# Writing weights back to DRAM as bf16 at first use and reloading them from SP in a woven 8-core decoder step

## What was changed

Three DRAM buffers of bf16 (two tensors) are added: `wcb_d` for the 20 items of the layer-1 mixer and `wfb_d` for the 33 items of each layer's MLP. In the first pass of each of these (segment 0), Pool stores every item from the ring to its buffer after it has arrived, and refills the ring's place only when that store has landed. Later passes that run in the slots of layer 1 (mixer passes 4, 6, 7, MLP passes 1, 3, 5, 6, 7) load from the bf16 buffers, by transfers that SP starts; MLP pass 4 and all passes of the layer-0 mixer stay as before. The first four items of MLP passes 1 and 3 also stay with Pool. Some semaphores are merged under shared names.

```diff
+MIX_BY_SP = (4, 6, 7)
+FFN_BY_SP = (1, 3, 5, 6, 7)
...
+def mix_load_sp(K, n, i):
+    target = mix_target(n, i)
+    if target is None or target[0] not in MIX_BY_SP:
+        return
+    n, i = target
+    for last in (C_SLOTS - 2, C_SLOTS - 1):
+        K.sp.wait_ge(K.D["out_wc%d" % (last % 2)], last)
+    K.nc.sync.dma_start(out=K.mring[mix_slot(n, i)], in_=K.wcb_d[i]).then_inc(K.D[mix_sem(n, i)](n, i), 16)
+
+
+def mix_keep_pool(K, n, upto):
+
+    if MIX[n] != ("C", 0):
+        return
+    for i in range(K.kept, min(upto + 1, C_SLOTS)):
+        wait_mix(K, K.pool, n, i)
+        if i >= 2:
+            K.pool.wait_ge(K.D["out_wc%d" % (i % 2)], i - 2)
+        K.nc.gpsimd.dma_start(out=K.wcb_d[i], in_=K.mring[mix_slot(n, i)]).then_inc(K.D["out_wc%d" % (i % 2)](i), 16)
+        K.kept = i + 1
 
 
 def mix_free_pool(K, n, i, signal, *key):
 
+    mix_keep_pool(K, n, i + 1)
+    if mix_target(n, i + MRING) is None or mix_target(n, i + MRING)[0] in MIX_BY_SP:
+        return
     K.pool.wait_ge(signal, *key)
+    if MIX[n] == ("C", 0):
+        K.pool.wait_ge(K.D["out_wc%d" % (i % 2)], i)
     mix_load_pool(K, n, i + MRING)
...
+def ffn_by_sp(n, i):
+    return n in FFN_BY_SP and (FFN[n - 1][0] > 0 or i >= FRING)
...
+def ffn_load_sp(K, n, i):
+    target = ffn_target(n, i)
+    if target is None or not ffn_by_sp(*target):
+        return
+    n, i = target
+    layer = FFN[n][1]
+    first = FFN.index((0, layer))
+    for last in (FFN_ITEMS - 2, FFN_ITEMS - 1):
+        K.sp.wait_ge(K.D["out_wf%d" % (last % 2)], first, last)
+    K.nc.sync.dma_start(out=K.fring[ffn_slot(n, i)], in_=K.wfb_d[layer, i]).then_inc(K.D[ffn_sem(n, i)](n, i), 16)
+
+
+def ffn_keep_pool(K, n, i):
+
+    seg, layer = FFN[n]
+    if seg == 0 and i < FFN_ITEMS:
+        K.pool.wait_ge(K.D[ffn_sem(n, i)], n, i)
+        K.nc.gpsimd.dma_start(out=K.wfb_d[layer, i], in_=K.fring[ffn_slot(n, i)]).then_inc(K.D["out_wf%d" % (i % 2)](n, i), 16)
+
+
+def ffn_free(K, q, n, i, key):
+
+    target = ffn_target(n, i + FRING)
+    by_sp = target is not None and ffn_by_sp(*target)
+    if target is None or by_sp != (q is K.sp):
+        return
+    q.wait_ge(*key)
+    if FFN[n][0] == 0:
+        q.wait_ge(K.D["out_wf%d" % (i % 2)], n, i)
+    (ffn_load_sp if by_sp else ffn_load_pool)(K, n, i + FRING)
...
+def ffn_loads(K, q, n):
     S = K.S
     last = len(spans(FFN[n][0])) - 1
+    keep = q is K.pool
     for f in range(FT):
         yield
+        if keep:
+            ffn_keep_pool(K, n, f)
         if f > 0:
-            K.pool.wait_ge(S["f_up"], n, f - 1, last)
-            ffn_load_pool(K, n, f - 1 + FRING)
+            ffn_free(K, q, n, f - 1, (S["f_up"], n, f - 1, last))
         yield
...
 def c_sp(K, n):
...
     for g, kind, i in c_ticks(seg):
+        for q, last in enumerate(hg_frees(seg)):
+            if kind in "FVQG" and last == (kind, i):
+                mix_free_sp(K, n, 8 * g + q, S["h_ps"], seg, g, kind, i, list(hg_parts(seg, kind, i))[-1])
         if kind == "U":
             u = NSS * g + i
             hgs_store_sp(K, L, u)
             hgs_load_sp(K, L, u + HSLOTS)
         yield
...
+    K.wcb_d, K.wfb_d = scratch("wc_bf", [C_SLOTS, 128, 2048]), scratch("wf_bf", [2, FFN_ITEMS, 128, 2048])
```

More of the change, by code:

```diff
@@ L210, in wait_mix, with mix_sem, mix_target @@
 def wait_mix(K, q, n, i):
-    q.wait_ge(K.D["wmix_in%d" % mix_slot(n, i)], n, i)
+    q.wait_ge(K.D[mix_sem(n, i)], n, i)
 def mix_w(K, n, i):
     return K.mring[mix_slot(n, i)]
-def mix_load_pool(K, n, i):
+MIX_BY_SP = (4, 6, 7)
+FFN_BY_SP = (1, 3, 5, 6, 7)
+def mix_sem(n, i):
+    return ("wmix_sp%d" if n in MIX_BY_SP else "wmix_in%d") % mix_slot(n, i)
+def mix_target(n, i):
     if n + 1 == len(MIX) and i >= mix_count(n):
-        return
+        return None
     while i >= mix_count(n):
@@ L223, in mix_load_pool @@
         if n == len(MIX):
-            return
+            return None
+    return n, i
+def mix_load_pool(K, n, i):
+    target = mix_target(n, i)
+    if target is None or target[0] in MIX_BY_SP:
+        return
+    n, i = target
     kind = MIX[n][0]
@@ L229, in mix_load_pool, with mix_free_sp @@
         src = K.wc_d[i] if i < 16 else K.wo_d[1, i - 16]
-    K.nc.gpsimd.dma_start(out=K.mring[mix_slot(n, i)], in_=src).then_inc(K.D["wmix_in%d" % mix_slot(n, i)](n, i), 16)
+    K.nc.gpsimd.dma_start(out=K.mring[mix_slot(n, i)], in_=src).then_inc(K.D[mix_sem(n, i)](n, i), 16)
+def mix_load_sp(K, n, i):
+    target = mix_target(n, i)
+    if target is None or target[0] not in MIX_BY_SP:
[13 more added lines that the diff above has]
+        K.kept = i + 1
 def mix_free_pool(K, n, i, signal, *key):
+    mix_keep_pool(K, n, i + 1)
+    if mix_target(n, i + MRING) is None or mix_target(n, i + MRING)[0] in MIX_BY_SP:
+        return
     K.pool.wait_ge(signal, *key)
+    if MIX[n] == ("C", 0):
+        K.pool.wait_ge(K.D["out_wc%d" % (i % 2)], i)
     mix_load_pool(K, n, i + MRING)
+def mix_free_sp(K, n, i, signal, *key):
+    if mix_target(n, i + MRING) is None or mix_target(n, i + MRING)[0] not in MIX_BY_SP:
+        return
+    K.sp.wait_ge(signal, *key)
+    mix_load_sp(K, n, i + MRING)
 FFN_ITEMS = FT + 11
@@ L243, in ffn_slot, with ffn_sem, ffn_target @@
     return (FFN_ITEMS * n + i) % FRING
+def ffn_by_sp(n, i):
+    return n in FFN_BY_SP and (FFN[n - 1][0] > 0 or i >= FRING)
+def ffn_sem(n, i):
+    return ("wffn_sp%d" if ffn_by_sp(n, i) else "wffn_in%d") % ffn_slot(n, i)
+def ffn_target(n, i):
+    n, i = (n + 1, i - FFN_ITEMS) if i >= FFN_ITEMS else (n, i)
+    return (n, i) if n < len(FFN) else None
 def ffn_load_pool(K, n, i):
-    if i >= FFN_ITEMS:
-        n, i = n + 1, i - FFN_ITEMS
-    if n == len(FFN):
+    target = ffn_target(n, i)
+    if target is None or ffn_by_sp(*target):
         return
+    n, i = target
     layer = FFN[n][1]
     src = K.wgu_d[layer, i] if i < FT else K.wd_d[layer, i - FT]
-    K.nc.gpsimd.dma_start(out=K.fring[ffn_slot(n, i)], in_=src).then_inc(K.D["wffn_in%d" % ffn_slot(n, i)](n, i), 16)
+    K.nc.gpsimd.dma_start(out=K.fring[ffn_slot(n, i)], in_=src).then_inc(K.D[ffn_sem(n, i)](n, i), 16)
+def ffn_load_sp(K, n, i):
+    target = ffn_target(n, i)
+    if target is None or not ffn_by_sp(*target):
+        return
+    n, i = target
+    layer = FFN[n][1]
[12 more added lines that the diff above has]
+    if target is None or by_sp != (q is K.sp):
+        return
+    q.wait_ge(*key)
+    if FFN[n][0] == 0:
+        q.wait_ge(K.D["out_wf%d" % (i % 2)], n, i)
+    (ffn_load_sp if by_sp else ffn_load_pool)(K, n, i + FRING)
 def x_of(K, seg):
@@ L374, in ffn_pe @@
     for f in range(FT):
-        K.pe.wait_ge(K.D["wffn_in%d" % ffn_slot(n, f)], n, f)
+        K.pe.wait_ge(K.D[ffn_sem(n, f)], n, f)
         w = K.fring[ffn_slot(n, f)].rearrange("p (g k n) -> p g k n", g=2, k=KT)
@@ L403, in ffn_pe @@
                 t = mo * FT + f
-                K.pe.wait_ge(K.D["wffn_in%d" % ffn_slot(n, FT + t // 16)], n, FT + t // 16)
+                K.pe.wait_ge(K.D[ffn_sem(n, FT + t // 16)], n, FT + t // 16)
                 w = K.fring[ffn_slot(n, FT + t // 16)][:, (t % 16) * 128:(t % 16) * 128 + 128]
@@ L541, in ffn_dve @@
         yield
-def ffn_pool(K, n):
+def ffn_loads(K, q, n):
     S = K.S
     last = len(spans(FFN[n][0])) - 1
+    keep = q is K.pool
     for f in range(FT):
         yield
+        if keep:
+            ffn_keep_pool(K, n, f)
         if f > 0:
-            K.pool.wait_ge(S["f_up"], n, f - 1, last)
-            ffn_load_pool(K, n, f - 1 + FRING)
+            ffn_free(K, q, n, f - 1, (S["f_up"], n, f - 1, last))
         yield
-    K.pool.wait_ge(S["f_up"], n, FT - 1, last)
-    ffn_load_pool(K, n, FT - 1 + FRING)
+    if keep:
+        ffn_keep_pool(K, n, FT)
+    ffn_free(K, q, n, FT - 1, (S["f_up"], n, FT - 1, last))
     done = 0
@@ L560, in ffn_pool @@
             for s in range(done, ready):
-                K.pool.wait_ge(S["f_down"], n, mo * (last + 1) + last)
-                ffn_load_pool(K, n, FT + s + FRING)
+                if keep:
+                    ffn_keep_pool(K, n, FT + s + 1)
+                ffn_free(K, q, n, FT + s, (S["f_down"], n, mo * (last + 1) + last))
             done = ready
         yield
+def ffn_pool(K, n):
+    yield from ffn_loads(K, K.pool, n)
 def ffn_sp(K, n):
     seg, layer = FFN[n]
[L569 to L572, removed]
+    for i, tick in enumerate(ffn_loads(K, K.sp, n)):
+        if i == FFN_MAIN and seg == 0:
             K.sp.wait_ge(K.S["f_copy"], "ext2", n, FT - 1)
             K.nc.sync.dma_start(out=K.conv_s[layer], in_=flat(K.F.bufT)).then_inc(K.D["out_conv_s"](layer), 16)
-        if i == 0 and seg == NSEG - 1:
+        if i == FFN_MAIN and seg == NSEG - 1:
             K.sp.wait_ge(K.S["f_copy"], "tails", n, FT - 1)
-            K.nc.sync.dma_start(out=K.conv_p[layer], in_=flat(K.tails[:, layer])).then_inc(K.D["out_conv_p"](layer), 16)
+            K.nc.sync.dma_start(out=K.conv_p[layer], in_=flat(K.tails[:, layer])).then_inc(K.D["out_ret_p"]("conv_p", layer), 16)
         yield
```

(54 more changed lines are left out.)

## What the kernel has to compute

```python
for layer in range(2):
    h = rmsnorm(x, norm_mix[layer])
    if layer == 0:                       # "A"
        u, q, k, v, g = split(h @ w_in_ab)          # 1024 x 2560
        x = x + concat(glu(gelu(s5(u))), silu(g) * norm(retention(q, k, v))) @ w_out_ab
    else:                                # "C"
        q, f, i, g = split(h @ w_in_c)              # 1024 x 4096
        x = x + (norm(hgrn(q, f, i)) * silu(g)) @ w_out_c
    h = rmsnorm(x, norm_ffn[layer])
    gate = causal_conv3(h @ w_gate[layer])          # 1024 x 2816
    x = x + (silu(gate) * (h @ w_up[layer])) @ w_down[layer]
y = rmsnorm(x, norm_final)
```

## Baseline

| | |
|---|---|
| median of the timed runs | 2446.42 us |
| profiled execution's time | 2439.93 us |
| its span, slowest core | 2437.8 us (cores 2403.5 to 2437.8) |
| busy share PE / DVE / ACT / POOL | 81% / 50% / 45% / 22% |
| software queue (Pool) | 58176 packets, 211.84 MB |
| hardware queue (SP) | 108272 packets, 80.42 MB |
| HBM read, written | 471.72 MB, 31.72 MB |

### Its profile

One profiled execution on the slowest core, in us unless ns is written; L12 is line 12 of the kernel. 1 busy time (PEld: TensorE's weight loads), 2 busy tenths in 40 slices (PEclk: granted clock), 3 DMA queues, 4 the chain that ended last, 5 costly groups with the idle time before them and its releaser, 6 DMA issues.

```text
span 2437.8 us, 36054 instructions; the slowest of 8 cores (2403.5 to 2437.8 us)
## 1 busy us (share of the span) xinstructions
PE 1971.0 (81%) x11278; PEld 1041.8 (43%) x11278; DVE 1228.4 (50%) x2643; ACT 1105.8 (45%) x2248; POOL 532.8 (22%) x829
## 2 busy tenths in 40 slices
PE   3666588797777788897888898888888897889985
PEld 1334445564444445465544343343334443434432
DVE  7554377533355453774345453764445534544461
ACT  2231354724434422556256653354456626564351
POOL 4613013111221211231113221231122311222110
PEclk8765788998889889999999999899989999899998
DMA  6354756865446378667676658667863774554785
GB/s 139 67 124 106 166 106 123 156 116 100 87 105 139 69 164 173 123 123 154 112 160 113 96 95 162 127 134 144 168 103 66 121 126 84 100 105 80 131 141 126
DMA packets 166632, 294.56 MB, mean 121 GB/s; under 512 B 35616, under 2 KB 106400, under 8 KB 165152
## 3 DMA queue, kind: packets, MB, share of 16 engines
q0 software_dynamic: 58176, 211.84, 51.8%
q1 hardware_dynamic: 108272, 80.42, 11.4%
HBM read 471.72 MB, written 31.72 MB: 207 GB/s over the span
## 4 chain that ended last, share of the span: by engine, by line
PE 50%; DMA 13%; DVE 13%; ACT 11%; issue 9%; POOL 2%; SPq 1%; DVEq 0%; ACTq 0%; POOLq 0%
PE ps L408 10%; PE ps L426 7%; PE ps L386 7%; PE ps L2287 6%; PE ps L626 5%; DMA arena<-wd 3%; DMA arena<-wc 2%; DMA arena<-wgu 2%; PE ps L1585 2%; DVE arena L341 2%; PE ps L2278 2%; DMA xT<-hg 2%; ACT arena L466 1%; PE ps L2519 1%; PE ps L2520 1%
## 5 line engine op out<-in xcount | busy, mean ns | idle before, releaser
L386 PE MATMUL ps<-arena 128*128 128x512 bf16 (+1 forms) x1760 | 375.6, 365 | 30.9 <-DMA arena<-wgu 17.5
L426 PE MATMUL ps<-arena 128*128 128x512 bf16 (+1 forms) x1760 | 373.5, 364 | 29.8 <-DVE arena L493 29.2
L408 PE MATMUL ps<-arena 128*128 128x512 bf16 (+1 forms) x1760 | 334.2, 346 | 16.2 <-DMA arena<-wd 15.8
L2287 PE MATMUL ps<-arena 128*128 128x512 bf16 (+1 forms) x960 | 218.0, 377 | 81.1 <-DMA arena<-wc 31.6
L386 PEld LDWEIGHTS ps<-arena 128*128 128x128 bf16 x1760 | 177.7, 104 | 190.4 <-issue 64.8
L426 PEld LDWEIGHTS ps<-arena 128*128 128x128 bf16 x1760 | 175.6, 103 | 186.6 <-issue 63.6
L408 PEld LDWEIGHTS ps<-arena 128*128 128x128 bf16 x1760 | 173.9, 99 | 167.0 <-issue 24.7
L516 DVE SCALAR_TENSOR_TENSOR arena<-arena,consts_sb 128x512 f32<-128x512 f32 x176 | 137.6, 782 | 186.8 <-ACT arena L466 186.1
L253 POOL DMA_DIRECT2D arena<-wgu x176 | 95.7, 544 | 518.2 <-PE ps L426 447.7
L456 ACT COPY arena<-ps 128x512 f32<-128x512 f32 (+1 forms) x220 | 109.4, 497 | 184.4 <-PE ps L386 183.9
L466 ACT ACTIVATE arena<-ps,consts_sb 128x512 f32<-128x512 f32 (+1 forms) x220 | 158.2, 719 | 63.0 <-DVE arena L493 62.7
(11 more groups left out here) (271 smaller groups left out, 2935.4 us busy)
## 6 DMA issues: line engine op xcount, KB each, us to landing
arena<-wgu POOLq DMA_DIRECT2D x176, 512.0 KB, 6.7
arena<-wd POOLq DMA_DIRECT2D x88, 512.0 KB, 7.0
arena<-wc POOLq DMA_DIRECT2D x64, 512.0 KB, 6.5
arena<-wab POOLq DMA_DIRECT2D x40, 512.0 KB, 7.5
arena<-wo POOLq DMA_DIRECT2D x32, 512.0 KB, 7.5
xT<-xp SPq DMA_DIRECT2D x6, 2048.0 KB, 14.7
xT<-hg SPq DMA_DIRECT2D x32, 256.0 KB, 6.6
hg_s<-xT SPq DMA_DIRECT2D x32, 256.0 KB, 5.9
```

What stands on the lines that cost most here:

```text
L386: ins = nc.tensor.matmul(K.ps[u % 2][:, 0:wd], lhsT=w[:, 0, k, :], rhs=L.hT[:, k, c0:c0 + wd], start=k == 0, stop=k == KT - 1)
L408: ins = nc.tensor.matmul(K.ps[b][:, 0:wd], lhsT=w, rhs=L.actT[:, f, c0:c0 + wd], start=f == 0, stop=f == FT - 1)
L426: ins = K.nc.tensor.matmul(K.ps[2 + u % 2][:, 0:wd], lhsT=w[:, 1, k, :], rhs=L.hT[:, k, c0:c0 + wd], start=k == 0, stop=k == KT - 1)
L2287: ins = K.nc.tensor.matmul(K.ps[bank][:, 0:wd], lhsT=w[:, i % 2, k, :], rhs=L.hT[:, k, c0:c0 + wd], start=k == 0, stop=k == KT - 1)
```

## Measured

New time over old: 1.0073, so slower.

The changed kernel is a little slower: the ratio to the kernel before is 1.0073, 95% interval 1.0044 to 1.0101, which is 18 us on 2446 us. Its undisturbed runs took 2459.68 to 2467.45 us (the ratio uses such runs alone); the profiled one has a span of 2458.3 us.

A forecast was written before the change was run, and what follows sets the result against it. TensorE, busy 81% of the span, was taken to bound the kernel. From 2446 us, 30 us of waits won by reloads and 10 us added for stores gave 2426 us, range 2395 to 2456 us.

The forecast's parts named there:

- Half-sized reloads win TensorE's waits for weights: Layer-1 slots: bf16 loads hide nearly all of 38 us of TensorE's waits (26 mixer, 12 MLP); 30 us won.
- A store takes 1.6 to 2 us of the DMA engines: Against 3.2 us per load in the software queue; 33 stores raise the DMA shares, 0.72 and 0.67, by about 0.2.
- The stores cost 10 us in all: Two slots already full of transfers: added transfers, refills waiting for stores' landing and waits at fences together put at 10 us.
- Fences and refills wait for the stores: Refills wait for stores to land, and every engine waits for them at the slots' fences; within the 10 us.
- The way to the other side: Saturating stores lengthen round trips and refills 25 us in each kept slot; SP's order leaves 20 us won; near 2476 us.

## Review

### Why the prediction was wrong

**The main cause.** The kernel is a row of nine slots, each with a mixer pass and an MLP pass woven together; the stores lie in slot 1 (first MLP pass of layer 0), slot 2 (first mixer pass of layer 1) and slot 3 (first MLP pass of layer 1). It got 0.73% slower because its 86 stores of 512 KB cost more than its 217 half-sized reloads win. With the stores alone it took 1.0282 times as long (+69 us), with the reloads alone 0.9781 times (-54 us); together that is +15 us, against +18 us measured. (With the reloads alone, all of them read the first item of their set; they landed as fast as in the changed kernel.) What makes the stores dear comes with their bytes: with all their waits kept but a sixteenth of the bytes, they cost 8 us instead of 69 us. It isn't the engines' time alone: the changed kernel was 11 us faster when the fences didn't wait for the stores, and 25 us faster when SP's hardware queue carried the MLP's 66 stores, at the same bytes and an unchanged DMA share. Those two gains overlap, as TensorE's waits for stores at the fences fell in both (from 12.4 us to none and to 5.7 us, means of the cores), and no run keeps the bytes and drops the refills' waits, so how the 61 us divide between slower transfers and longer waits stays open.

**Half-sized reloads win TensorE's waits for weights: right, but mis-sized.** The forecast was 30 us of the 38 us of waits that it counted, and the reloads alone won 54 us. A reload by SP took (26.4% of 2458 us less 11.4% of 2438 us) / 217 = 1.7 us of the 16 DMA engines and landed in 3.9 us (MLP) or 4.5 us (mixer), where a float32 load took 3.1 us (51.8% of 2438 us / 404 loads) and 6.5 us or more. The undercount is mostly in slot 2, which won 23 us where its listed waits for wc (the mixer's weights) were 5.1 us. There SP also moves the sample states, whose listed waits fell from 8.6 to 1.9 us (means of the cores), and the granted clock rose from 0.87 to 0.90; how the rest came about wasn't tested.

**A store takes 1.6 to 2 us of the DMA engines: right.** With the stores alone the software queue's share rose from 51.8% of 2438 us to 56.7% of the 2510 us span, 160 us for 86 stores, or 1.9 us each.

**The stores cost 10 us in all: the step that failed.** They cost 69 us. The forecast took a mean DMA share of about 0.7 in slots 1 and 3, let the stores raise it by 0.2, and gave the sum of slower transfers, waiting refills and waiting fences 10 us without working it out. The share rose by no more than that (0.69 to 0.82 and 0.67 to 0.85; its 0.72 was of a stretch that begins 34 us before slot 1's first gate matmul), but TensorE's waits follow the landing of single transfers. Float32 loads of the gate and up weights landed in about 9 us instead of 7. A 256 KB store to scratch landed in 23.8 us instead of 8.0: its 1040 small packets in SP's queue went beside 1035 packets of Pool's instead of 223. TensorE waited 22.4 us for that round trip instead of 4.2. With the stores alone slots 0 and 1 lost 24 us, slot 2 lost 18 (not counted at all in the forecast, which put the cost on slots 1 and 3), slot 3 lost 24 and slot 4 lost 9. In the changed kernel slot 2 shows that the mean share isn't the measure: it stayed at 0.58, and TensorE's waits for the mixer's float32 weights rose from 2.7 to 16.6 us (means of the cores). Slot 4's 9 us are not the bytes: they were the same with small stores, and the changed kernel's slot 4 won 10 us when the fences didn't wait.

**Fences and refills wait for the stores: right in kind.** With the fences not waiting for the stores, the kernel was 11 us faster than the changed one: slots 2 and 4 won 8 and 10 us, slots 3 and 7 lost 4 each. TensorE's clock shows there too. The stretch around the start of slot 4, before and then after (the columns end with granted clock, DMA share, GB/s):

```profile
1223.00:1243.00 20.00, 17.95 (x107) 10.60 (x105) 8.22 (x18) 9.00 (x21) 2.11 (x4) 0.91 0.65 117
```

```profile
1264.00:1284.00 20.00, 11.03 (x61) 6.32 (x60) 2.32 (x5) 5.35 (x16) 2.11 (x4) 0.74 0.89 187
```

TensorE is busy 11.0 of 20 us instead of 18.0, and the granted clock, mostly at the upper of its two levels (2.4 and 1.2 GHz) before, falls to a mean of 0.74. In the 20 us around this start it was 0.91 to 1.00 on the cores before, 0.74 to 0.83 after, and 0.91 to 1.00 again when the fences didn't wait for the stores.

**The way to the other side was right in part.** It named stores that fill the DMA engines and so lengthen scratch round trips and refills in slots 1 and 3 by 25 us each, with only 20 us won, and ended at 2476 us. Stores alone cost slots 0 and 1 together 24 us and slot 3 24 us. It left out slots 2 and 4, and it was wrong on SP: the reloads alone won 54 us. SP's order does delay one reload in slot 4 by some 10 us, but with that pass given back to Pool the ratio was 1.0062, not told apart from 1.0073. The measured 1.0073 x 2446 = 2464 us lies above the range's 2456 us. That 2476 us came near it is partly luck, as the stores' cost (69 us, not 50) and the reloads' gain (54 us, not 20) were both larger.

### What to carry to other kernels

Price added transfers by what they do to the others, not by their own length: 1.9 us of engine time each became 69 / 86 = 0.8 us each of kernel time, with the DMA engines already 0.57 to 0.69 busy in the slots concerned and time-critical round trips among them. What the runs here support is to let no fence wait for such stores (11 us) and to try the other queue for them (25 us for the MLP's 66). Writing the copy where the DMA share is low, or spreading it over more passes, is the next thing to try, and wasn't run. Before the whole, run each half alone: here the reloads alone show a 2.2% gain that the stores hide.

### What the runs showed of the hardware

- Which queue carries a bulk store matters at the same bytes. With 66 stores in the software queue, SP's small transfers were late (TensorE's waits for `u_scr`, the scratch round trip, 22.4 us); with them in SP's hardware queue these waits vanished, those for wgu (the gate and up weights) rose from 28.0 to 38.8 us, and the kernel ended 1% sooner (0.9969 against 1.0073).
- Beside a queue that never ran dry, small packets went about one for one with large ones: from 337 to 341 us of the changed kernel 123 packets of SP's, about 256 bytes each, beside 130 of Pool's, mostly 4 KB. So a 256 KB transfer in 256-byte packets took 23.8 us, beside 1035 such packets; before, 8.0 us beside 223.
- Without the cast and with half the source bytes, a 512 KB load took 1.7 us of the 16 DMA engines instead of 3.1 us, in the same number of packets (144). A store of 512 KB from the same software queue as the cast loads took 1.9 us, so it isn't the queue. The bytes read and the cast changed together, and no run tells them apart.
- A store of 32 KB (128 x 128 bf16) still took 6.0 us to land in slot 1, against 9.3 us for one of 512 KB: most of that landing is not its own bytes.
